# Own-token weights in plain fp32, two matmuls side by side in the array, in a hybrid decoder layer on eight cores

## The chip, the cores and the metric

The program runs on all eight cores of one Trainium2 chip. Every core computes the whole prompt's keys and values for all heads and, for its own 32 prompt tokens and one decode sample of 4 tokens, everything else. No data goes from core to core. The metric is the device time of the slowest core, in microseconds (us). The weights are fp32 and each core reads all of them, so every core moves 232 MB.

## The reference, cut to what matters

One decoder layer: RMSNorm, one input projection, two groups of eight heads (mLSTM and gated DeltaNet, head size 128), an output projection, a residual; then RMSNorm, a SwiGLU FFN of width 5632 and a second residual.

```python
u = rmsnorm(x, norm_pre_mix)                       # 276 positions of 2048
proj = einsum('btd,dc->btc', u, w_in)              # q, k, v, gates of 8 + 8 heads
hm = rmsnorm(mlstm(...), m_norm) * sigmoid(mo)
og = rmsnorm(gdn(conv(gq, gk, gv), ...), g_norm) * silu(gz)
x = x + rmsnorm(concat(hm, og) @ w_out, norm_post_mix)
u = rmsnorm(x, norm_pre_ffn)
g, up = split(u @ w_gate_up)
x = x + rmsnorm((silu(g) * up) @ w_down, norm_post_ffn)
```

Keys and values are needed for all 276 positions. Queries, the gates z and o, the output projection and the FFN are needed for the core's own 36 tokens alone (39 with the convolution's halo). These "own-token" products take the tokens as the stationary operand and stream 512 weight columns.

## The kernel before, in words

**Units.** The weights are cut into 212 units of 1 MB, `[128, 2048]` fp32, which SyncE's queue (L516) loads in the order of use: 64 for the input projection (8 for each head pair: T0, T1, GK, T2, T3, GV, MK, MV), 16 for the output projection, 132 for the FFN (gate and up "gu", down "dn"). T0 to T3 hold the own-token columns (q, z, q, o) of a head, GK, GV, MK and MV the keys and values of all tokens.

**The split.** Every unit is split on chip into two fp32r parts: ScalarE copies `raw` to `whi` (`split_hi`, L444), VectorE writes `raw - whi` into `wlo` (`split_lo` and `split_half`, L450 and L457), which lies where `raw` lay. TensorE then multiplies in fp32r: three matmuls of 276 columns for a 128-row block of GK, GV, MK or MV (`all_tokens`, L864 to L866), and for own tokens two matmuls of 512 columns (`own_tokens`, L860): tokens' high and low halves (rows 0 to 35 and 64 to 99) against `whi`, the high half against `wlo`.

**Slots.** Seven `raw` slots serve the head phase, four `whi` slots every split. Four late slots lie in the room of `u_hl`, the split input, and open when unit 63 (MV of the last head) is done. One more slot and two "states" slots open in the FFN. A load waits until the unit that last sat in its slot is done (`unit_done`), so in the head phase the load of unit n starts when unit n-7 is done.

**Order.** The first head's projections run alone. Then eight rounds follow: in round h TensorE does the attention steps of head h (`ROUNDS`, a written list of steps with the number of parts of projection work of head h+1 between them). One part of a T unit is two 128-row blocks; one unit has two parts. In the last round the parts are those of the output projection. Each step's result passes through ScalarE and VectorE, whose own work (`filling`) is placed by the same part numbers. The FFN takes units as they come, with the SwiGLU of a group (`hidden`) two or so units behind. At the end four PSUM banks are copied to `y_rows`, turned to channels (`to_channels`), normed, added and stored.

**Start.** The order on TensorE is: squares of x (4 parts), gate projections, T0 of head 0, gate rows (`sel`), the rest of head 0, and `token_columns` at the start of round 0.

Of the kernel before, what the change touches and what calls it, by code (L numbers as in the profile page):

```python
# [19 lines left out]
F32 = mybir.dt.float32  # L20
# [6 lines left out]
P = 128  # L27
# [56 lines left out]
def constant_tables():  # L84
# [18 lines left out]
    cols["sel_own"] = ((j[:, None] % HQ) == np.arange(HQ)[None, :]) * 1.0  # L103
# [70 lines left out]
HIDDEN_AT = {i + (2 if g == FG - 1 else 1): g for i, g in HIDDEN_AFTER.items()}  # L174
# [9 lines left out]
RAW_SLOTS, HI_SLOTS = 7, 4  # L184
LATE_RAW = 4


def places(early, late, extra=()):
# [3 lines left out]
    for u in range(UNITS):  # L192
# [3 lines left out]
        if u in extra:  # L196
# [15 lines left out]
HI_AHEAD = HI_SLOTS  # L212
HI_COUNT = {u: u + 1 for u in range(UNITS)}
HI_AT = {u: u % HI_SLOTS for u in range(UNITS)}
HI_BEFORE = {u: u - HI_SLOTS if u >= HI_SLOTS else -1 for u in range(UNITS)}


LO_COUNT = HI_COUNT


OUT_TURN = {u - U_OUT: max(0, 4 * (HI_BEFORE[u] - U_OUT) + 4) for u in range(U_OUT + 3, U_FF + HI_SLOTS - 2)}

# [4 lines left out]
         "w0", 1, "s1", 1, "x1", 2, "w1", 1, "s2", 1, "x2", 2, "w2", 1, "o", "st", "m_st", 2, "ms", "m_tro", 99]  # L227
FIRST_ROUND = ["cols"] + ROUND

LAST_ROUND = [x + (x + 1) // 2 if isinstance(x, int) else x for x in ROUND]  # L230
ROUNDS = [FIRST_ROUND] + [ROUND] * (H - 2) + [LAST_ROUND]
# [17 lines left out]
def build_layer(nc, A, O, rows_d):  # L249
    with ExitStack() as ctx:  # L250
# [11 lines left out]
        whi = [sb(f"whi{i}", [P, 2048], F32R) for i in range(HI_SLOTS)]  # L262
# [4 lines left out]
        raw += [sb(f"raw{RAW_SLOTS + i}", [P, 2048], F32, late_w) for i in range(LATE_RAW)]  # L267
        late_w.close()
        wlo += [sb(f"wlo{RAW_SLOTS + i}", [P, 2048], F32R, late_w) for i in range(LATE_RAW)]
        x_own = sb("x_own", [P, KT, OWN], F32, late_w)  # L270
        late_w.close()
        ctx.enter_context(nc.sbuf_tensor("u_room", [P, max(2 * KT * TU, LATE_RAW * 2048 + KT * OWN)], F32))
        u_own = sb("u_own", [P, KT, 2, HQ], F32R)
        sel_r = sb("sel_r", [2 * HQ, HQ])
        wg = ExitStack()
        wg_raw = sb("wg_raw", [P, KT, 4 * H], F32, wg)
        wg_hi, wg_lo = sb("wg_hi", [P, KT, 4 * H], F32R, wg), sb("wg_lo", [P, KT, 4 * H], F32R, wg)
        wg.close()
        mix = sb("mix", [P, KT, LO + OWN], F32R)
# [11 lines left out]
        valid = sb("valid", [H, 2, TU], F32, j_ctx)  # L291
        j_ctx.close()
# [3 lines left out]
        s_ctx.close()  # L296
        wlo_states = [sb(f"wlo_states{i}", [P, 2048], F32R, s_ctx) for i in range(len(STATES_AT))]
# [6 lines left out]
        rows_b = sb("rows_b", [H, B_W])  # L304
        m_out = sb("m_out", [H, 2])

        def C(name, rows=P):
# [13 lines left out]
        q_rows = m_("q_rows", [2 * HQ, 512])  # L321
# [31 lines left out]
        x_t = sb("x_t", [P, KT, TU], F32, x_ctx)  # L353
        x_ctx.close()
        f_ctx = ExitStack()
        f_ = lambda name, shape, dt=F32: sb(name, shape, dt, f_ctx)
        y_rows = f_("y_rows", [LO + OWN, D])
        u2 = f_("u2", [P, KT, LO + OWN], F32R)
        h_st = f_("h_st", [P, 2, 4, LO + OWN], F32R)
# [3 lines left out]
        fe, fa, fh = f_("fe", [P, 4, OWN]), f_("fa", [P, 4, OWN]), f_("fh", [P, 4, OWN])  # L363
        extra_w = ExitStack()
        raw.append(sb(f"raw{len(raw)}", [P, 2048], F32, extra_w))
        extra_w.close()
        wlo.append(sb(f"wlo{len(wlo)}", [P, 2048], F32R, f_ctx))
        f_ctx.close()
        raw += raw_states
        wlo += wlo_states  # L370
# [17 lines left out]
        a_pool = Steps(sem("a_pool"), "eps sq0 sq1 once zst zcs pads")  # L388
        a_act = Steps(sem("a_act"), "uh0 uh1 uh2 uh3 uo wgh sq2 sq3 ln r ea abs exp ln1 bexp iexp em eg end wl kh")
        a_dve = Steps(sem("a_dve"), "xn0 xn1 xn2 xn3 ulo wgl gates selr z0 z1 z2 z3 li0 li1 yf0 yf1 yf2 an lf lb sp lfv lgv bsc gsc c t8 mx ng msc rown it wlp wls ngg kh0 kh1 kh2 kh3"  # L390
# [25 lines left out]
        f_act = Steps(sem("f_act"), "g e l s hi")
        f_dve = Steps(sem("f_dve"), "u a h lo")
        f_pe = Steps(sem("f_pe"), "sel")
        e_act = Steps(sem("e_act"), "rows0 rows2 sq0 sq1 ln r")
# [6 lines left out]
        def lo_of(u):  # L426
            return lo_done, LO_COUNT[u]
# [10 lines left out]
        def split_hi(act, u):  # L438

            if HI_BEFORE[u] >= 0:  # L440
                act.wait_ge(unit_done, HI_BEFORE[u] + 1)
            for n, (a, b) in enumerate(parts_of(u)):
                act.wait_ge(*arrival(u, n))
                act.activation(whi[HI_AT[u]][:, a:b], raw[RAW_AT[u]][:, a:b], ACT.Copy).then_inc(hi_done, 1)  # L444

        def split_lo(eng, u):

            for n, (a, b) in enumerate(parts_of(u)):
                eng.wait_ge(hi_done, HI_COUNT[u] + n)
                eng.tensor_tensor(wlo[RAW_AT[u]][:, a:b], raw[RAW_AT[u]][:, a:b], whi[HI_AT[u]][:, a:b].bitcast(F32),  # L450
                                  ALU.subtract).then_inc(lo_done, 1)

        def split_half(dve, u, half):

            dve.wait_ge(hi_done, HI_COUNT[u])
            at = slice(1024 * half, 1024 * half + 1024)
            ins = dve.tensor_tensor(wlo[RAW_AT[u]][:, at], raw[RAW_AT[u]][:, at], whi[HI_AT[u]][:, at].bitcast(F32), ALU.subtract)  # L457
            if half:
                ins.then_inc(lo_done, 1)

# [74 lines left out]
        def _(pool):  # L535
# [8 lines left out]
            pool.memset(mix[:, :, OWN:LO].bitcast(F32), 0.0).then_inc(*a_pool.step("once"))  # L544

# [59 lines left out]
            need(pool, (g_dve, H - 1, "mixlo"), (m_dve, H - 1, "mixlo"), (g_act, H - 1, "mixhi"), (m_act, H - 1, "mixhi"))  # L605
            store_states(H - 1)
            pool.memset(u2[:, :, OWN:LO].bitcast(F32), 0.0)
            pool.memset(sums2[:, OWN:LO], 0.0)
            pool.memset(h_st[:, :, :, OWN:LO].bitcast(F32), 0.0).then_inc(ffn_pads, 1)
# [4 lines left out]
        def _(act):  # L614
# [21 lines left out]
            a("uo", u_own[:, :, 0, :], u_hl[:, :, 0, TU - HQ:TU].bitcast(F32), ACT.Copy)  # L636
# [4 lines left out]
            for i in range(HI_SLOTS):  # L641
                split_hi(act, i)
# [4 lines left out]
            split_hi(act, 4)  # L647

            def own_rows(h):

                act.wait_ge(unit_done, 8 * h + T3 + 1)
                need(act, (n_pe, h - 1, "tq"))
                runner(ev, h)("t", q_rows[:, :], psum[0:2 * HQ, 2, :], ACT.Copy, dep=False)
# [41 lines left out]
            split_hi(act, 5)  # L695
# [4 lines left out]
            split_hi(act, 6)  # L700
# [6 lines left out]
            split_hi(act, 7)  # L707
# [4 lines left out]
            split_hi(act, 8)  # L712
# [3 lines left out]
            split_hi(act, 9)  # L716
            swish(0, "v")
            split_hi(act, 10)

            def filling(h):  # L720
# [3 lines left out]
                if h + 1 < H:  # L724
                    todo += [(0, hi(h + 1, T2)), (2, hi(h + 1, T3)), (7, hi(h + 1, GV)), (12, hi(h + 1, MK)), (15, hi(h + 1, MV)),
                             (22, hi(h + 2, T0)), (27, hi(h + 2, T1)), (33, hi(h + 2, GK)),
# [3 lines left out]
                else:  # L730
                    todo += [(OUT_TURN[x], lambda x=x: split_hi(act, U_OUT + x)) for x in OUT_TURN]
# [7 lines left out]
            for h in range(H):  # L739
# [55 lines left out]
                go(PARTS_BEFORE["m_tro"] + 4)  # L795
                g("mixhi", mix[:, H + h, 0:OWN], g_mix[:, :], ACT.Copy, (g_dve, h, "omix"), dep=False)
                m("mixhi", mix[:, h, 0:OWN], m_mix[:, :], ACT.Copy, (m_dve, h, "mix"), dep=False)
# [6 lines left out]
            def squares_of_rows(s, rows_at, at, pe_steps):  # L804

                for n in (0, 2):
                    if rows_at:
                        act.wait_ge(unit_done, UNITS + n)
                    else:
                        need(act, (o_bank, 0, f"b{n}"))  # L810
                    s(f"rows{n}", y_rows[:, 512 * n:512 * n + 512], psum[0:LO + OWN, rows_at + n, :], ACT.Copy, dep=False)
# [8 lines left out]
            for n, half_name in enumerate("ab"):  # L820
                o("uhi" + half_name, half(u2, n)[:, :, 0:OWN], half(zw, n), ACT.Copy, (o_dve, 0, "uw" + half_name), dep=False)
            o("sqx", zsq[:, :, :], x1[:, :, :], ACT.Square, dep=False)
            for u in range(U_FF - 2, U_FF):
                split_hi(act, u + HI_AHEAD)


            for i, (kind, g, j) in enumerate(FF_ORDER):
                u = U_FF + i
                s = runner(f_act, g)
# [9 lines left out]
                if u + HI_AHEAD < UNITS:  # L839
                    split_hi(act, u + HI_AHEAD)  # L840
                if i in HIDDEN_AT:
# [6 lines left out]
                    if gg >= 2:  # L848
                        act.wait_ge(unit_done, down_done(gg - 2))
# [773 lines left out]
```

## Time and profile before

| what | us |
|---|---|
| median of 3 runs | 912.13 (911.38 to 912.6) |
| profiled execution, device time | 913.66 |
| its span on the slowest core (core 0) | 911.9 |
| spans of the other cores | 901.4 to 910.6 |
| TensorE busy | 806.4 (88%) |
| VectorE busy | 686.0 (75%) |
| ScalarE busy | 559.3 (61%) |
| moved by DMA | 232.13 MB, mean 255 GB/s |

The profiled execution takes 1.8 us more than its span, and 1.5 us more than the median. A busy share is a mean over two very different stages: the head phase, to about 450 us, and the stage after it. So it is read by stage. A matmul's row in a timeline shows its length with its way through the array, not its rate; the rate is the distance between the starts of two rows.

### The profile page before, as it was taken

The page shows a single profiled execution, that of the slowest core. Times are in us where ns is not written, and L with a number is a line of the kernel's source. Part 1 is how long each engine was busy: PE and PEld are TensorE (multiplying, and loading weights), DVE is VectorE, ACT ScalarE, POOL GpSimd, SP SyncE. Part 2 cuts the span into 40 slices and gives each one's busy share as a digit, 9 for nine tenths or more (in the row PEclk, how much of TensorE's full clock was granted, in tenths as well). Part 3 has the DMA queues.
Part 4 walks back from the last instruction along what each step waited for, and adds up shares of the span by engine and source line. Part 5 has one row for each costly group of instructions (what it writes and reads, how often), then busy time and mean ns, then how long its engine had stood idle before and what let it go on. Part 6 is the DMA issues. An engine that isn't in the chain of part 4 may idle for free.

```text
span 911.9 us, 12228 instructions; the slowest of 8 cores (901.4 to 911.9 us)
## 1 busy us (share of the span) xinstructions
PE 806.4 (88%) x4548; PEld 586.2 (64%) x4548; DVE 686.0 (75%) x963; ACT 559.3 (61%) x745; POOL 38.6 (4%) x106
## 2 busy tenths in 40 slices
PE   4999999999999999999898769999797787876777
PEld 3698888888888888888774435555354353443445
DVE  4787766777766777767787697989877777778686
ACT  6555455555555556545566468877766666666663
POOL 1002010100101010000100100000000000000000
PEclk9897999999999999999999789999988989889797
DMA  8975456374855647465599999999999999999991
GB/s 270 338 242 155 140 146 234 116 193 143 203 162 154 215 108 210 144 182 167 161 331 346 322 332 344 348 334 340 347 346 331 342 349 345 328 348 344 344 328 53
DMA packets 34475, 232.13 MB, mean 255 GB/s; under 512 B 4552, under 2 KB 4944, under 8 KB 7280
## 3 DMA queue, kind: packets, MB, share of 16 engines
q1 hardware_dynamic: 32752, 226.86, 74.9%
q0 software_dynamic: 1376, 3.85, 3.0%
q8 instruction: 37, 0.61, 0.3%
q10 hardware_dynamic: 288, 0.63, 0.2%
q14 instruction: 22, 0.18, 0.1%
HBM read 228.84 MB, written 2.49 MB: 254 GB/s over the span
## 4 chain that ended last, share of the span: by engine, by line
PE 54%; DMA 24%; DVE 12%; ACT 5%; issue 3%; SPq 1%; ACTq 0%; DVEq 0%
PE psum L860 31%; DMA raw<-in_w_down 14%; PE psum L864 9%; DVE wlo L450 8%; DMA raw<-in_w_gate_up 7%; PE psum L866 7%; PE psum L865 7%; ACT whi L444 3%; DMA raw<-in_w_in 2%; ACT sg L624 1%; DVE wlo_states L450 1%; ACT fe L624 1%; DVE wlo L457 1%; PE psum L979 0%; DVE zw L1200 0%
## 5 line engine op out<-in xcount | busy, mean ns | idle before, releaser
L444 ACT ACTIVATE whi<-raw 128x2048 fp32r<-128x2048 f32 (+1 forms) x197 | 367.8, 1882 | 152.2 <-PE psum L860 50.2
L450 DVE TENSOR_TENSOR wlo<-raw,whi 128x2048 fp32r<-128x2048 f32 (+1 forms) x126 | 277.6, 2236 | 37.9 <-ACT whi L444 37.7
L860 PE MATMUL psum<-whi,u 128*100 128x512 f32 x352 | 147.8, 420 | 45.5 <-DVE wlo L450 21.6
L457 DVE TENSOR_TENSOR wlo<-raw,whi 128x1024 fp32r<-128x1024 f32 x142 | 169.5, 1216 | 7.6 <-ACT whi L444 7.6
L864 PE MATMUL psum<-u_hl,whi 128*128 128x276 f32 x512 | 162.9, 318 | 0.0
L866 PE MATMUL psum<-u_hl,wlo 128*128 128x276 f32 x512 | 150.1, 293 | 0.0
L865 PE MATMUL psum<-u_hl,whi 128*128 128x276 f32 x512 | 149.7, 292 | 0.0
L860 PEld LDWEIGHTS psum<-whi,u 128*100 128x100 f32 x352 | 60.0, 170 | 112.6 <-DVE wlo L450 63.2
L860 PE MATMUL psum<-wlo,u 128*36 128x512 f32 x304 | 123.3, 406 | 0.0
L864 PEld LDWEIGHTS psum<-u_hl,whi 128*128 128x128 f32 x512 | 98.2, 192 | 8.2 <-issue 4.6
L865 PEld LDWEIGHTS psum<-u_hl,whi 128*128 128x128 f32 x512 | 98.7, 193 | 0.4
L866 PEld LDWEIGHTS psum<-u_hl,wlo 128*128 128x128 f32 x512 | 98.3, 192 | 0.0
L860 PE MATMUL psum<-whi,h_st 128*100 128x512 f32 x176 | 80.9, 460 | 15.3 <-DVE wlo L450 13.9
L860 PE MATMUL psum<-wlo,h_st 128*36 128x512 f32 x152 | 67.3, 443 | 0.0
L860 PEld LDWEIGHTS psum<-whi,h_st 128*100 128x100 f32 x176 | 34.0, 193 | 48.6 <-DVE wlo L450 24.0
L860 PE MATMUL psum<-whi,u_own 128*78 128x512 f32 x128 | 56.6, 442 | 0.0
L1200 DVE COPY pb<-psum 128x144 f32<-128x144 f32 (+2 forms) x48 | 14.5, 302 | 51.3 <-PE psum L860 51.1
L860 PE MATMUL psum<-wlo,u_own 128*39 128x512 f32 x128 | 52.2, 408 | 0.0
L450 DVE TENSOR_TENSOR wlo_states<-raw_states,whi 128x2048 fp32r<-128x2048 f32 x18 | 41.0, 2289 | 11.0 <-ACT whi L444 11.0
L444 ACT ACTIVATE whi<-raw_states 128x2048 fp32r<-128x2048 f32 x18 | 34.3, 1912 | 20.9 <-PE psum L860 9.1
L860 PEld LDWEIGHTS psum<-wlo,u 128*36 128x36 f32 x304 | 35.1, 116 | 17.8
L860 PE MATMUL psum<-cst,gu_rows 100*128 100x36 f32 x176 | 27.1, 319 | 12.8 <-issue 12.8
(264 smaller groups left out, 1028.1 us busy)
## 6 DMA issues: line engine op xcount, KB each, us to landing
raw<-in_w_gate_up SPq DMA_DIRECT2D x76, 1024.0 KB, 29.8
raw<-in_w_in SPq DMA_DIRECT2D x64, 1024.0 KB, 6.5
raw<-in_w_down SPq DMA_DIRECT2D x37, 1024.0 KB, 32.4
raw<-in_w_out SPq DMA_DIRECT2D x16, 1024.0 KB, 11.5
raw_states<-in_w_gate_up SPq DMA_DIRECT2D x12, 1024.0 KB, 32.4
raw_states<-in_w_down SPq DMA_DIRECT2D x6, 1024.0 KB, 31.1
x_t<-in_x_t SPq DMA_DIRECT2D x4, 552.0 KB, 10.3
bcast<-gate_rows POOLq DMA_DIRECT2D x8, 202.5 KB, 6.3
```

The source lines that it names most:

```text
L444: act.activation(whi[HI_AT[u]][:, a:b], raw[RAW_AT[u]][:, a:b], ACT.Copy).then_inc(hi_done, 1)
L450: eng.tensor_tensor(wlo[RAW_AT[u]][:, a:b], raw[RAW_AT[u]][:, a:b], whi[HI_AT[u]][:, a:b].bitcast(F32), ALU.subtract).then_inc(lo_done, 1)
L457: ins = dve.tensor_tensor(wlo[RAW_AT[u]][:, at], raw[RAW_AT[u]][:, at], whi[HI_AT[u]][:, at].bitcast(F32), ALU.subtract)
L624: act.activation(out, in_, fn, **kw).then_inc(*own.step(name))
L860: return pe.matmul(out, a, b, start=start, stop=stop, skip_group_check=True)
L864: pe.matmul(out, w_high, u_hl[:, k, 0, :], start=start, stop=False)
L865: pe.matmul(out, w_high, u_hl[:, k, 1, :], start=False, stop=False)
L866: return pe.matmul(out, w_low, u_hl[:, k, 0, :], start=False, stop=stop)
L1200: op(*args, **kw).then_inc(*own.step(name))
```

## The change

**Own tokens unsplit.** T units, the output projection and the FFN are no longer split. `own_tokens` is one plain fp32 matmul that reads `raw`. Even numbers (blocks, banks, halves) write PSUM rows 0 to 35, odd ones rows 64 to 99, so two that follow each other use different halves of the array's columns. `u_own`, `mix`, `u2` and `fh` hold plain fp32 tokens; the high and low copies of them, and the instructions that made them, go. Only GK, GV, MK and MV are split (32 of the 212 units).

**Slots.** 12 instead of 7 `raw` slots, 2 instead of 4 `whi` slots, and 6 instead of 4 late slots (the two `whi` slots become weight slots once unit 63 is done).

**Start.** T0 and T1 of head 0 run ahead of the gate projections; the gate rows come in the middle of GK (part 8), `token_columns` in the middle of MV (part 36). ScalarE's splits of GK and GV stand ahead of the `ln` and `r` of the input norm in its queue.

**Rounds.** Two parts move to behind `o` and `st`. In the last round one number counts half units (two banks) and not banks.

**End.** The last unit's four quarters signal by `e_bank`; a quarter's matmul waits for that quarter's landing.

```diff
-HIDDEN_AT = {i + (2 if g == FG - 1 else 1): g for i, g in HIDDEN_AFTER.items()}
+HIDDEN_AT = {i + 1: g for i, g in HIDDEN_AFTER.items()}
-RAW_SLOTS, HI_SLOTS = 7, 4
-LATE_RAW = 4
+SEL_AT, COLS_AT = 8, 36
+RAW_SLOTS, HI_SLOTS = 12, 2
+LATE_RAW = 4 + HI_SLOTS
+SPLIT = [8 * h + i for h in range(H) for i in (GK, GV, MK, MV)]
+HI_BEFORE = {u: SPLIT[n - HI_SLOTS] if n >= HI_SLOTS else -1 for n, u in enumerate(SPLIT)}
...
-         "w0", 1, "s1", 1, "x1", 2, "w1", 1, "s2", 1, "x2", 2, "w2", 1, "o", "st", "m_st", 2, "ms", "m_tro", 99]
-LAST_ROUND = [x + (x + 1) // 2 if isinstance(x, int) else x for x in ROUND]
+         "w0", 1, "s1", 1, "x1", 2, "w1", 1, "s2", 1, "x2", 2, "w2", 1, "o", 1, "st", 1, "m_st", 2, "ms", "m_tro", 99]
+LAST_ROUND = [(x + 1) // 2 if isinstance(x, int) else x for x in ROUND]
...
# ScalarE, start
-            for i in range(HI_SLOTS):
-                split_hi(act, i)
+            split_hi(act, GK)
+            split_hi(act, GV)
             need(act, (a_pool, 0, "eps"))
             a("ln", r_all[:, :], psum[:, 3, 0:TU], ACT.Ln, (a_pe, 0, "ss"), scale=1.0 / KT, bias=eps)
             a("r", r_all[:, :], r_all[:, :], ACT.Exp, scale=-0.5)
-            split_hi(act, 4)
...
# TensorE
-            def own_tokens(bank, x, n, unit, at, start, stop):
-                mm(psum[0:LO + n, bank, :], x[:, 0:LO + n], w_hi(unit, at, at + 512), start, False)
-                return mm(psum[0:n, bank, :], x[:, 0:n], w_lo(unit, at, at + 512), False, stop)
+            def own_tokens(n, bank, tokens, unit, at, start, stop):
+                rows = slice(LO * (n % 2), LO * (n % 2) + tokens.shape[1])
+                return mm(psum[rows, bank, :], tokens, raw[RAW_AT[unit]][:, at:at + 512], start, stop)
...
-            for q in range(3):
-                squares(q)
...
+            for q in range(2):
+                squares(q)
+            for part in range(DONE[T1]):
+                unit_part(0, part)
...
+            for part in range(DONE[T1], DONE[MV]):
+                if part == SEL_AT:
+                    gate_rows()
+                if part == TQ_AT:
+                    transpose_own(0)
+                if part == COLS_AT:
+                    token_columns()
+                unit_part(0, part)
...
-                pe.wait_ge(*lo_of(u))
+                pe.wait_ge(*arrival(u, 0))
...
                     for n in range(4):
                         if n and u == UNITS - 1:
-                            ins.then_inc(unit_done, 1)
-                            lo, count = lo_of(u)
-                            pe.wait_ge(lo, count + n)
-                        ins = own_tokens(4 + n, h_st[:, g % 2, j, :], OWN, u, 512 * n, ...)
+                            pe.wait_ge(*arrival(u, n))
+                        ins = own_tokens(n, 4 + n, fh[:, g % H_ST, j, :], u, 512 * n, ...)
+                        if u == UNITS - 1:
+                            ins.then_inc(*e_bank.step(f"b{n}"))
```

## Rows read from the trace of the kernel before

**Rows 1.** The page's second part: DMA share, in tenths, in 40 equal slices.

```profile
DMA  8975456374855647465599999999999999999991
```

**Rows 2.** Busy time by stretch: stretch, us; PE, PEld, DVE, ACT, POOL; clock, DMA share, GB/s.

```profile
200.00:300.00 100.00, 99.51 (x704) 85.35 (x703) 70.58 (x162) 59.01 (x122) 7.07 (x20) 0.98 0.63 172
420.00:440.00 20.00, 19.76 (x153) 17.60 (x152) 15.10 (x33) 11.40 (x30) 1.57 (x5) 1.00 0.40 120
...
500.00:850.00 350.00, 280.45 (x1114) 157.80 (x1113) 285.08 (x178) 238.77 (x178) 2.29 (x6) 0.91 1.00 340
```

**Rows 3.** Timeline of SyncE's queue (start, length, loads); last-round end on the chain.

```profile
361.94 36.79 SPq L516 DMA_DIRECT2D raw<-in_w_in  x6
401.61 46.82 SPq L516 DMA_DIRECT2D raw<-in_w_out  x7
...
448.94 19.50 SPq L516 DMA_DIRECT2D raw<-in_w_out  x9
```

```profile
503.50 0.38 DVE mix L1200 x2
```

**Rows 4.** Instruction groups by shape on ScalarE and VectorE: count, busy us, mean ns.

```profile
L444 ACT ACTIVATE whi<-raw 128x2048 fp32r<-128x2048 f32 x193 | 365.7, 1908 | 152.2 <-PE psum L860 50.2 <-PE psum L866 43.0 <-DMA raw<-in_w_gate_up 35.1
```

```profile
L450 DVE TENSOR_TENSOR wlo<-raw,whi 128x2048 fp32r<-128x2048 f32 x122 | 275.2, 2287 | 37.9 <-ACT whi L444 37.7
```

**Rows 5.** TensorE's timeline, 200 to 206 us: a T unit's eight matmuls, first and next step.

```profile
202.08 0.46 PE L860 MATMUL psum<-whi,u_own 128*78 128x512 f32 x1
202.38 0.39 PE L860 MATMUL psum<-wlo,u_own 128*39 128x512 f32 x1
...
204.00 0.71 PE L860 MATMUL psum<-tinv,nat 128*128 128x64 f32 x6
```

**Rows 6.** TensorE's timeline, 26.9 to 29 us: the squares of x, four fp32 matmuls.

```profile
27.02 2.02 PE L860 MATMUL psum<-x_t,cst 128*128 128x276 f32 x8
```

**Rows 7.** TensorE's timeline, 118.6 to 119.4 us: step x2, two fp32 matmuls between projection parts.

```profile
118.52 0.29 PE L865 MATMUL psum<-u_hl,whi 128*128 128x276 f32 x1
118.65 0.28 PE L866 MATMUL psum<-u_hl,wlo 128*128 128x276 f32 x1
118.86 0.30 PE L860 MATMUL psum<-chunk,kn 128*32 128x128 f32 x1
118.87 0.38 PE L860 MATMUL psum<-states,kn 128*4 128x128 f32 x2
119.00 0.27 PE L860 MATMUL psum<-chunk,kn 128*32 128x128 f32 x1
119.20 0.39 PE L864 MATMUL psum<-u_hl,whi 128*128 128x276 f32 x1
```

**Rows 8.** The start: SyncE's queue, the states' load and its time to landing (last column).

```profile
12.79 2.42 SPq L499 DMA_DIRECT2D states<-in_states  x1
```

```profile
states<-in_states SPq DMA_DIRECT2D x1, 1028.0 KB, 23.3
```

**Rows 9.** The start: timelines of ScalarE (first row) and TensorE.

```profile
30.10 0.47 ACT L624 ACTIVATE r_all<-psum,eps_c 128x276 f32<-128x276 f32 x1
```

```profile
32.92 3.20 PE L860 MATMUL psum<-gates,cst 32*8 32x276 f32 x8 [2.02 <-DVE gates L1200]
...
69.04 7.22 PE L860 MATMUL psum<-cst,col_src 8*128 8x8 f32 x42
76.83 1.43 PE L860 MATMUL psum<-sq,cst 128*128 128x328 f32 x2 [0.57 <-DVE cols L1200]
```

**Rows 10.** The end: timelines of TensorE and ScalarE.

```profile
890.19 0.63 PE L860 MATMUL psum<-whi,h_st 128*100 128x512 f32 x1 [3.44 <-DVE wlo L450]
...
900.89 0.40 PE L860 MATMUL psum<-wlo,h_st 128*36 128x512 f32 x1
901.12 4.24 PE L860 MATMUL psum<-cst,y_rows 100*128 100x36 f32 x32
```

```profile
892.31 4.00 ACT L444 ACTIVATE whi<-raw 128x2048 fp32r<-128x2048 f32 x5 [0.88 <-DMA raw<-in_w_down]
```

More of the change, by code:

```diff
@@ L261, in build_layer @@
         wlo = [sb(f"wlo{i}", [P, 2048], F32R) for i in range(RAW_SLOTS)]
-        whi = [sb(f"whi{i}", [P, 2048], F32R) for i in range(HI_SLOTS)]
+        hi_w = ExitStack()
+        whi = [sb(f"whi{i}", [P, 2048], F32R, hi_w) for i in range(HI_SLOTS)]
+        hi_w.close()
+        raw += [sb(f"raw{RAW_SLOTS + i}", [P, 2048]) for i in range(HI_SLOTS)]
         proj = ExitStack()
@@ L459, in split_half, with side @@
                 ins.then_inc(lo_done, 1)
+        def side(n):
+            return slice(LO * (n % 2), LO * (n % 2) + OWN)
         def w_hi(u, a, b):
@@ L806, in squares_of_rows @@
                 for n in (0, 2):
[L807 to L811, printed above, removed]
+                    need(act, (e_bank if rows_at else o_bank, 0, f"b{n}"))
+                    s(f"rows{n}", y_rows[:, 512 * n:512 * n + 512], psum[side(n), rows_at + n, :], ACT.Copy, dep=False)
                 for n in range(2):
@@ L819, in _ @@
             o("r", zr[:, :], zr[:, :], ACT.Exp, scale=-0.5)
[L820 to L824, printed above, removed]
+            o("sqx", zsq[:, :, :], x1[:, :, :], ACT.Square, (o_dve, 0, "xb"), dep=False)
             for i, (kind, g, j) in enumerate(FF_ORDER):
                 u = U_FF + i
-                s = runner(f_act, g)
                 if i == 5:
@@ L879, in squares @@
                 return ins
-            for q in range(3):
-                squares(q)
-            need(pe, (a_dve, 0, "wgl"))
-            for k in range(KT):
-                if k % 4 == 0:
-                    need(pe, (a_dve, 0, f"xn{k // 4}"))
-                ins = all_tokens(psum[0:4 * H, 7, 0:TU], wg_hi[:, k, :], wg_lo[:, k, :], k, k == 0, k == KT - 1)
-            ins.then_inc(*a_pe.step("gates"))
-            squares(3).then_inc(*a_pe.step("ss"))
             def unit_part(h, part):
@@ L913, in unit_part @@
                     ins.then_inc(unit_done, 1)
+            for q in range(2):
+                squares(q)
+            for part in range(DONE[T1]):
+                unit_part(0, part)
+            need(pe, (a_dve, 0, "wgl"))
+            for k in range(KT):
+                if k % 4 == 0:
+                    need(pe, (a_dve, 0, f"xn{k // 4}"))
+                ins = all_tokens(psum[0:4 * H, 7, 0:TU], wg_hi[:, k, :], wg_lo[:, k, :], k, k == 0, k == KT - 1)
+            ins.then_inc(*a_pe.step("gates"))
+            squares(2)
+            squares(3).then_inc(*a_pe.step("ss"))
             def transpose_own(h):
@@ L1119, in _ @@
                         continue
-                    for part in range(part, min(part + x, 4 * (KT - 2) if last else DONE[MV])):
+                    for part in range(part, min(part + x, 2 * (KT - 2) if last else DONE[MV])):
                         if last:
-                            out_part(part // 4, part % 4)
+                            out_part(part // 2, part % 2)
                         else:
@@ L1214, in _ @@
                 ins.then_inc(*a_dve.step(f"xn{q}"))
-            need(dve, (a_act, 0, "uo"))
-            a("ulo", copy, u_own[:, :, 1, :], u_hl[:, :, 1, TU - HQ:TU].bitcast(F32))
             need(dve, (a_act, 0, "wgh"))
             a("wgl", tt, wg_lo[:, :, :], wg_raw[:, :, :], wg_hi[:, :, :].bitcast(F32), ALU.subtract, dep=False)
-            for n in range(HI_SLOTS):
-                split_lo(dve, n)
+            split_lo(dve, GK)
             dve.wait_ge(small_in, 16 * SMALL)
@@ L1349, in filling @@
                         todo += [(0, lo(1, GK, 0)), (2, lo(1, GK, 1))]
-                else:
-                    todo += [(OUT_TURN[x] + 1 + 2 * half, lambda x=x, half=half: split_half(dve, U_OUT + x, half))
-                             for x in OUT_TURN if x < KT for half in range(2)]
                 todo.sort(key=lambda x: x[0])
@@ L1505, in _ @@
             o("sum3", copy, sums2[:, LO:LO + OWN], sums2[:, 0:OWN])
-            for u in range(U_FF + 3, U_FF + HI_AHEAD):
-                split_lo(dve, u)
             for i, (kind, g, j) in enumerate(FF_ORDER):
```

275 lines of the change are left out of this document (112 added, 163 removed).

## The prediction

> **What bounds the kernel now.** I read the page's DMA strip first [rows 1]. It is at 9 tenths or more from the 21st slice to the next to last, and after the start between 3 and 8 tenths before that: two stages. Then the table by stretch [rows 2]. In the head phase (200 to 300 us) TensorE is busy 99.5% at a clock of 0.98, while DMA moves 172 GB/s of some 340. From 500 to 850 us the DMA engines are at 1.00 and 340 GB/s, TensorE at 80%. So the head phase goes at TensorE's pace, and what follows at the pace of the weight stream: a 1 MB unit (1.049 MB) each 1.049/340 = 3.08 us; with the other loads between them I take 3.1.
>
> The third view is SyncE's queue [rows 3]. Seven loads of the output projection are issued one at a time over 46.8 us, the last at about 448.4, each behind a unit that TensorE finishes. Nine follow from 448.94 on, and from there the stream never stops. In the stretch before it (420 to 440 us) the DMA share is 0.40 [rows 2]: DMA had time but no slots. The end is therefore: the moment when unit 63 is done (448.4), plus the units that are not yet loaded then, at 3.1 us each, plus what follows the last landing.
>
> **The change, part by part.** The sum is made in the profiled execution, 913.66 us; the runs' median, 912.13, is 1.5 lower, and the forecast is given against it. Under 0.2% (1.8 us) this kernel's runs can't be told from no change.
>
> *Slots: -15.5.* A load waits for the unit 7 before it now, for the unit 12 before it after the change. When unit 63 is done, units up to number 70 are requested now, up to 75 then. The five extra loads go into the head phase's idle DMA time: about half of the 46.8 us are free by the strip's 5 and 5 in slices 19 and 20 [rows 1], and five units need 15.5. The stream then has 5 units less to do after 448 us: 5 x 3.1 = 15.5. That holds if it doesn't run dry later. With 18 slots, load 82 + k waits for unit 64 + k, the k-th of the output projection. It is due at about 448.4 + 6 + 3.1 (6 + k) = 473 + 3.1 k; the last round lasts 56 us now (448 to the last `mix` at 503.9 [rows 3]), in which 14 of the 16 units are used, so unit 64 + k is done near 452 + 4 k. At k = 13 that is 504 against 513: it holds, with 9 us in hand.
>
> *Splits: nothing in the stream.* 180 of 212 splits go: at 1.91 us on ScalarE and 2.29 on VectorE [rows 4], 344 and 412 us of work. Neither engine sets a stage: in the FFN a unit costs each of them less than the 3.1 us of its load, and in the head phase both are hidden under TensorE's 99.5%. It pays at the end alone.
>
> *End: -5.* Now the last quarter unit is split at about 896 (the last of five splits that end at 896.3), so it has landed near 895, and TensorE is behind: it waited until 890.19 for VectorE and does its last own matmul at 900.89 [rows 10]. After the change nothing stands between landing and matmul, and `hidden` of the last group comes six units earlier than the matmuls that need it. Each fp32 matmul is two records. One of 276 columns takes (2.02 - 0.15)/8 = 0.234 us [rows 6] (0.15 is what a matmul's row, 0.39, exceeds the mean spacing, 1.92/8 = 0.24 [rows 5]); 512 columns take 0.434, a matmul 0.87 us. The last one starts 0.1 us after landing and takes 0.87 where the last fp32r took 0.24. Gain: 900.9 - 895.0 - 0.1 - 0.6 = 5.2. At half clock the last pair and the 32 transposes (4.24 us now, partly at half clock already) cost up to 3 more. I take 5; bounds 2 and 5.5.
>
> *Head phase, TensorE's work: +1 over seven rounds.* A T unit now: 8 matmuls in 204.00 - 202.08 = 1.92 us [rows 5], 0.96 a part. After: a part is two fp32 matmuls in two column halves. The trace has such a pair: step x2 multiplies two different weights (32 and 4 columns) with 128 columns each, into neighbouring rows. Its four records start at 118.86, 118.87, about 118.98 (the second of the x2) and 119.00: the two matmuls run side by side, 0.24 us for four records that take 0.107 each, 0.43 in a row [rows 7]. So I take 0.87 + 0.02 for a part: 8 x (0.96 - 0.89) = 0.56 us gained in a head. Against it stand the switches between a whole array and halves: into x2 0.21 where the spacing is 0.13, out of it 0.20 where the stream is 0.11, and the first matmul behind is 0.1 longer [rows 7]: 0.09 into, 0.19 out of. A round has five runs of T parts; all five pay the way out, two pay a way in that they didn't pay (the others stand behind steps in part of the array), one pays it no more: 5 x 0.19 + 0.09 = 1.04. Net +0.5 a round. From it goes what TensorE now waits for ScalarE and VectorE inside a round, at most its 0.5 idle us in 100 [rows 2], some 0.25 a round, which lighter engines may save. I take +0.15, seven rounds +1. Bounds: -2.5 (no cost on the way out to small steps, all waits gone) and +5.
>
> The Trainium skill, page TensorEngine Tiling (Array Packing), section Key Properties, says that a change of tiling mode drains TensorE, which speaks against this edit; the trace agrees, at the 0.09 to 0.19 us above, and by the rule the sum has the same sign there.
>
> *Start: +3.* Now `ln` of the norm runs at 30.10 and the gate rows start at 32.92 [rows 9]. After the change ScalarE's split of GV stands ahead of `ln`, in order. GV is the sixth unit, the next load behind the states, which land at 12.79 + 23.3 = 36.1 [rows 8]; 3.1 later, at 39.2, GV is there. So `ln` waits for 39.2 + 1.9, the gate rows start at 41.1 + 0.95 + 0.45 = 42.5, 9.6 later. TensorE fills a part of it: T1 (1.9 us) and half of GK (24 matmuls at 0.13 [rows 7], 3.1), which stand behind the gate rows now, are done by then. Behind the gate rows hangs a chain on ScalarE and VectorE to the splits of MK and MV, less two splits of 2.29 that it has now. By the lengths that the same instructions have now I put MV's low part at 68.5, an estimate, MV from there, `token_columns` (42 records, 7.2 us at mixed clock [rows 9], 5.5 at full) in its middle: round 0 at 80, against 76.83. Bounds: -1 and +6. All of it delays unit 63.
>
> Sum: -15.5 - 5 + 1 + 3 = -16.5: 897.2 in the profiled execution, 895.6 against the median. I give 895.5; with the terms' bounds together 887 to 904.
>
> **The rivals.**
>
> *The two halves don't run side by side at 512 columns.* Then a unit takes 4 x 0.87 = 3.48 us, above the 3.1 of its load, and TensorE bounds all stages: 28 T units in seven rounds, 28 x (3.48 - 1.92) = +44 before unit 63; 16 units of the output projection, up to +25; then 132 FFN units at 3.48, 459, from about 520 + 44 + 20 = 584, and 11 for the end: near 1055. Slower by 16%. It decides at small overlap: the gain of 16.5 is gone when a part takes 0.3 us more, as a round has 8 parts and seven rounds count. For it: x2 has 128 columns and a narrow tile. Against it: its four records overlap fully, and an fp32 record takes two array passes for a column, so two streams ask no more than one fp32r stream.
>
> *The halves overlap only with the neighbour's record.* If matmuls start strictly in order, the records run as A, A' with B, B': a pair alone takes three records, 1.30, two pairs five, 2.17. A round has three runs of two parts and two of one: 3 x 2.17 + 2 x 1.30 = 9.1 against 7.1, so +2 a round, +14 over seven: near 909.5; with a part of it 900 to 909. In x2 the second tile's first record starts ahead of the first tile's second, 0.01 after the first [rows 7], which speaks against it.
>
> The Trainium skill, page TensorE: Matmul & The Clock Gate, section Part 3, states that matmuls start and end in strict program order; this rival is that rule at work, and rows 7 don't show it. The same section's 2.38 for three column tiles would be, as an estimate from that page, 1.6 for two, or 12 us over the rounds.
>
> *The extra loads don't lead.* The last round goes slower, or TensorE's idle time before the FFN, so that slots are late and the stream stops: of the 15.5 a part is lost. All lost: 911, only the end's gain less the start's loss.
>
> *TensorE at half clock through the FFN.* It has 1.8 us of work in each 3.1. At half clock a unit takes 3.48, above the load. Now the clock is 0.91 there [rows 2] and comes back each time. If it stayed low: +0.38 a unit, +50: about 945. Against it: at 3.48 TensorE is busy without a gap, and in such stretches the clock is at 0.98 [rows 2].
>
> **How the numbers follow.** Forecast (halves side by side, stream from 448 + 4 on): 0.64, 887 to 904. Halves overlapping in part: 0.14, 900 to 909. Extra loads lost in part or whole: 0.09, 900 to 911. No overlap: 0.07, near 1055. Half clock: 0.03. Better than the bounds (the start and the rounds both gain): 0.03. The range 885 to 909 holds the first two and most of the third, and leaves out less than 2 in 10. Faster: 0.64 + 0.14 + 0.03 + most of 0.09 = 0.88; same 0.02; slower 0.10.
>
> **What would show it.** Right: rows of two own-token records start within 0.05 us of each other, a pair each 0.87; 12 loads of the output projection are issued one at a time before unit 63 is done; DMA share 1.00 from there on without a gap; unit 63 done 1 to 9 us later than 448; about 12 us from the last landing to the end. Start: ScalarE idle to about 39 us, then `ln`; gate rows at 42. Wrong: TensorE over 95% busy in the FFN and DMA below 1.00 (no overlap, or half clock); rounds longer than 54 us (switches or partial overlap); a stop of the stream between 470 and 530 us (slots late).

## The result and the profile after

The changed kernel takes 937.56 us (median of 4 runs, 931.26 to 969.67) against 911.77 (911.38 to 912.6) of the kernel before beside it: ratio 1.0252 [1.0212, 1.0293], 2.5% slower. The forecast was 895.5, 885 to 909. The ratios here compare undisturbed executions alone, so one may differ from the quotient of the medians beside it.

In the profiled execution cores 0 and 1 run at a lower granted clock for a while (last section). So I read core 5 (span 926.1), which does not. The page's strip, of the slowest core, answers to [rows 1]:

```profile
PE   4799999999999998999989989976666766766665
DMA  9996426336363462644637999999999999999994
```

The two stages are still there, but the second begins at the 23rd slice and not at the 21st. The busy times by stretch on core 5 answer to [rows 2]; the stretches lie 20 us later, the second is 40 us long:

```profile
220.00:320.00 100.00, 93.02 (x648) 74.52 (x647) 52.17 (x137) 39.28 (x100) 6.30 (x20) 0.98 0.49 157
440.00:480.00 40.00, 37.29 (x274) 30.93 (x273) 17.47 (x48) 14.01 (x38) 1.18 (x5) 1.00 0.36 132
520.00:870.00 350.00, 257.74 (x1211) 74.77 (x1209) 23.41 (x52) 22.70 (x57) 1.65 (x4) 0.98 1.00 340
```

The reader is to see a contradiction: VectorE fell from 70.6 to 52.2 us in 100 and ScalarE from 59.0 to 39.3, and yet TensorE, 99.5 busy before, now idles 7 us in 100. In the third stretch DMA is at 1.00 and 340 GB/s, as forecast, and TensorE is busy 74%, short of the 95% that the forecast named as a sign of being wrong.

SyncE's queue on core 5 answers to [rows 3]:

```profile
394.84 90.67 SPq L504 DMA_DIRECT2D raw<-in_w_out  x12
485.55 0.43 SPq L512 DMA_DIRECT2D x_own<-in_x_own  x1
486.03 2.56 SPq L504 DMA_DIRECT2D raw<-in_w_out  x4
```

Twelve loads of the output projection lead, as forecast; `x_own`, which waits for unit 63, is issued at 485.55, where 449 to 457 was expected (for the slowest core). So the loss lies ahead of unit 63. I read in each core's trace when units 7, 15 and 63 are done (end of head 0's and head 1's projections, end of the head phase). Medians over the eight cores, us, all kernels of this study:

| kernel | unit 7 | unit 15 | a round, mean of six | unit 63 | from it to the end | span |
|---|---|---|---|---|---|---|
| before | 67.5 | 129.4 | 52.6 | 445.2 | 461.2 | 907.2 |
| changed | 84.2 | 143.4 | 57.3 | 486.7 | 440.7 | 927.5 |
| e1 four high slots | 82.8 | 136.0 | 52.4 | 450.6 | 448.1 | 898.1 |
| e2 GV later | 83.5 | 139.5 | 55.5 | 472.4 | 440.8 | 913.8 |
| e3 norm first | 75.8 | 135.5 | 57.5 | 480.0 | 440.1 | 921.0 |
| e4 one half | 86.2 | 148.3 | 62.3 | 522.2 | 575.5 | 1097.6 |
| e5 four slots, old places | 81.9 | 141.4 | 57.5 | 486.2 | 448.1 | 934.1 |
| e6 = e1 + e3 | 75.1 | 128.3 | 52.4 | 442.8 | 448.3 | 891.1 |
| e7 three slots | 75.2 | 128.4 | 52.4 | 442.9 | 443.6 | 886.4 |
| e8 seven early slots | 74.6 | 127.8 | 52.5 | 442.5 | 457.2 | 900.1 |

After unit 63 the change gains 461.2 - 440.7 = 20.5, the -15.5 - 5 of the sum. The landing of the last weights, read in each core's trace too, parts the two: from unit 63 to it 445.5 before and 429.6 after the change (-15.9), from it to the end 16.0 and 11.3 (-4.7). Ahead of unit 63 the change loses 486.7 - 445.2 = 41.5, where the sum had 1 + 3.

**Where a round loses.** TensorE's waits between units 15 and 63, six rounds, on core 5 (us in total, times, longest), in the kernel before, in the changed one and in e1 (below):

```profile
PE psum L860 <- ACT chunk L624: 1.5, 6, 0.3
```

```profile
PE psum L822 <- ACT chunk L608: 12.2, 6, 2.0
PE psum L822 <- DVE tinv L1173: 6.7, 6, 1.1
PE psum L822 <- DVE chunk L1173: 2.7, 4, 0.7
```

```profile
PE psum L822 <- ACT chunk L608: 1.4, 6, 0.2
```

That is 0.25 us a round before, 3.6 in the changed kernel and 0.24 in e1. I laid TensorE's order of one round of before beside the same round after. With a wait, three gaps differ: ahead of step p1 (a T unit and the wait behind it, 1.94 before, 3.03 after), ahead of x1 (1.24 before, 3.04 after) and, in some rounds, ahead of x2 (0.93 and 1.67). Without a wait, the stretch ahead of p2, or that between x1 and s2, is some 1.3 longer in some rounds: there TensorE runs at the lower clock. On core 5 it does so for 17 us in the six rounds, at half the speed, so it loses 17 / 2 / 6 = 1.4 us a round. Each time it starts at or right behind a wait at x1 or p1. One such stretch (busy times, then clock, DMA share and GB/s), 2 us behind the wait at p1 that ends at 376.07:

```profile
378.30:381.70 3.40, 3.40 (x17) 3.37 (x17) 1.07 (x3) 0.36 (x2) 0.00 (x0) 0.50 0.80 287
```

In e1, without these waits, the clock is 1.00 in all six rounds. Why it falls is not shown: the kernel before, whose waits are as short as e1's, has a mean of 0.989 there. Waits and clock, 3.6 - 0.24 + 1.4 = 4.8, make up the 4.9 us between the changed kernel's rounds and e1's.

Now the waits one by one. First x1, TensorE's timeline, in the kernel before and in the changed one:

```profile
220.60 0.49 PE L860 MATMUL psum<-chunk,kn 128*128 128x128 f32 x2 [0.24 <-ACT chunk L624]
```

```profile
294.29 0.49 PE L822 MATMUL psum<-chunk,kn 128*128 128x128 f32 x2 [2.04 <-ACT chunk L608]
```

The bracket is the idle time ahead of it and what ended it: ScalarE's `chunk`. ScalarE's timeline in the changed kernel says why:

```profile
291.80 0.47 ACT L608 ACTIVATE sg<-sg 128x318 f32<-128x318 f32 x1
292.18 1.89 ACT L430 ACTIVATE whi<-raw 128x2048 fp32r<-128x2048 f32 x1
293.98 0.26 ACT L608 ACTIVATE chunk<-psum 128x128 f32<-128x128 f32 x1
```

`chunk` is step s1's way out of PSUM. The split of MV, which `filling` issues at part 25, stands right ahead of it. The result of s1 lies ready and ScalarE copies a weight first. Next p1, in the timelines of ScalarE, of VectorE and of TensorE:

```profile
257.13 1.90 ACT L430 ACTIVATE whi<-raw 128x2048 fp32r<-128x2048 f32 x1
```

```profile
259.06 1.23 DVE L441 TENSOR_TENSOR wlo<-raw,whi 128x1024 fp32r<-128x1024 f32 x1 [1.46 <-ACT whi L430]
260.20 0.45 DVE L1173 SCALAR_TENSOR_TENSOR nat<-psum,dec 128x292 f32<-128x292 f32 x1
```

```profile
258.84 1.92 PE L822 MATMUL psum<-raw,u_own 128*39 128x512 f32 x8
261.87 0.83 PE L822 MATMUL psum<-tinv,nat 128*128 128x64 f32 x6 [1.12 <-DVE tinv L1173]
```

GV's copy at part 0 takes until 259.03; VectorE waits 1.46 us for it, does the first half of the low part, and only then `nat`, from which p1's operand comes. The T unit (8 records, the changed kernel's answer to [rows 5]) covers 1.9 us of it, 1.12 are left. At x2 it is VectorE, by its timeline: the second half of MV's low part and a convolution step stand ahead of the `chunk` that x2 waits for.

```profile
296.11 1.21 DVE L441 TENSOR_TENSOR wlo<-raw,whi 128x1024 fp32r<-128x1024 f32 x1
297.24 1.59 DVE L1173 SCALAR_TENSOR_TENSOR y<-stage,convw,y 128x279 f32<-128x279 f32 x3
298.75 0.34 DVE L1173 SCALAR_TENSOR_TENSOR chunk<-chunk,bcast,psum 128x128 f32<-128x128 f32 x1
```

**The start**, timelines of ScalarE and of TensorE on core 5, answers to [rows 9]:

```profile
38.48 1.91 ACT L430 ACTIVATE whi<-raw 128x2048 fp32r<-128x2048 f32 x1 [11.42 <-DMA raw<-in_w_in]
40.29 0.47 ACT L608 ACTIVATE r_all<-psum,eps_c 128x276 f32<-128x276 f32 x1
```

```profile
41.92 3.84 PE L822 MATMUL psum<-gates,cst 32*8 32x276 f32 x8 [5.15 <-DVE gates L1173]
45.70 0.60 PE L826 MATMUL psum<-u_hl,whi 128*128 128x276 f32 x1
...
71.09 6.03 PE L822 MATMUL psum<-cst,col_src 8*128 8x8 f32 x42
82.12 0.71 PE L822 MATMUL psum<-sq,cst 128*128 128x328 f32 x2
```

ScalarE waits for GV, `ln` follows at 40.29, the gate rows at 41.92 (42.5 forecast), round 0 at 82.12 (80 forecast; 76.83 on the slowest core before). As a median of the cores round 0 begins at 84.0, and before at 74.4. TensorE waits 5.15 us for the gate rows and has the lower clock behind that.

**The end**, TensorE's timeline on core 5, answers to [rows 10]; no split is left between the last landing and the matmul.

```profile
911.30 4.67 PE L822 MATMUL psum<-raw,fh 128*36 128x512 f32 x16 [0.78 <-DMA raw<-in_w_down]
915.90 3.76 PE L822 MATMUL psum<-cst,y_rows 36*128 36x36 f32 x32
```

### The profile page after: what moved, and what is told of

It is laid out like the page before. It is cut to its first block, busy times and chain, and to the rows that moved or that the text cites. A ratio compares the mean times of both kernels' runs of the same rounds, so it can differ in the third digit from the quotient of the medians.

```text
span 941.6 us, 11484 instructions; the slowest of 8 cores (923.9 to 941.6 us)
## 1 busy us (share of the span) xinstructions
PE 786.9 (84%) x4548; PEld 468.7 (50%) x4548; DVE 281.2 (30%) x712; ACT 218.1 (23%) x532; POOL 32.6 (3%) x103
## 4 chain that ended last, share of the span: by engine, by line
PE 49%; DMA 38%; ACT 5%; DVE 4%; issue 3%; SPq 2%; DVEq 0%
PE psum L822 25%; DMA raw<-in_w_down 22%; DMA raw<-in_w_gate_up 14%; PE psum L826 9%; PE psum L828 7%; PE psum L827 7%; ACT whi L430 3%; DMA raw<-in_w_in 2%; ACT sg L608 1%; ACT sq L608 1%; DVE wlo L441 1%; DVE tinv L1173 0%; SPq L487 0%; PE psum L951 0%; DVE uinv L1173 0%
## 5 line engine op out<-in xcount | busy, mean ns | idle before, releaser
L822 PE MATMUL psum<-raw,u 128*36 128x512 f32 x656 | 157.0, 610 | 70.2 <-DMA raw<-in_w_gate_up 65.9
L822 PEld LDWEIGHTS psum<-raw,u 128*36 128x36 f32 x656 | 34.9, 114 | 188.8 <-DMA raw<-in_w_gate_up 120.1
L822 PE MATMUL psum<-raw,fh 128*36 128x512 f32 x304 | 72.1, 598 | 24.8 <-DMA raw<-in_w_down 24.8
L441 DVE TENSOR_TENSOR wlo<-raw,whi 128x1024 fp32r<-128x1024 f32 x56 | 67.6, 1218 | 32.7 <-ACT whi L430 32.7
L822 PE MATMUL psum<-raw,u_own 128*39 128x512 f32 x256 | 66.5, 632 | 0.0
L430 ACT ACTIVATE whi<-raw 128x2048 fp32r<-128x2048 f32 x32 | 60.8, 1898 | 16.3 <-DMA raw<-in_w_in 16.3
L822 PEld LDWEIGHTS psum<-tinv,nat 128*128 128x128 f32 (+3 forms) x256 | 30.1, 172 | 28.1 <-DVE tinv L1173 15.1
L822 PE MATMUL psum<-tinv,nat 128*128 128x64 f32 (+3 forms) x256 | 34.8, 257 | 6.7 <-DVE tinv L1173 6.6
L822 PE MATMUL psum<-raw,mix 128*36 128x512 f32 x128 | 32.6, 603 | 0.2 <-DVE dec L1173 0.2
L822 PE MATMUL psum<-pb,uinv 128*128 128x64 f32 (+2 forms) x224 | 29.6, 252 | 0.0
```

The lines of the kernel that those rows point to most:

```text
L430: act.activation(whi[HI_AT[u]][:, :], raw[RAW_AT[u]][:, :], ACT.Copy).then_inc(hi_done, 1)
L822: return pe.matmul(out, a, b, start=start, stop=stop, skip_group_check=True)
```

## The experiments

Theory A: a round got longer because, with two high slots, ScalarE's and VectorE's splits stand at other places among the steps' own work (MV's split needs GV's slot, which is free from part 24 on, and runs at part 25; it ran at part 15 before. GV's runs at part 0 and ran at part 7; no slot forced that, as e2 keeps part 7 with two), and the start got longer because `ln` stands behind a split that waits for a load. Theory B: it is TensorE's own cost, the column halves and the switches between them. More rivals stand with the runs.

**e1: four high slots and the old places.** Two of the early slots are given back for it.

```diff
-RAW_SLOTS, HI_SLOTS = 12, 2
+RAW_SLOTS, HI_SLOTS = 10, 4
...
# ScalarE, filling
-todo += [(0, hi(h + 1, GV)), (DONE[GK] + 1, hi(h + 1, MK)), (DONE[GV] + 1, hi(h + 1, MV)), ...
+todo += [(7, hi(h + 1, GV)), (12, hi(h + 1, MK)), (15, hi(h + 1, MV)), ...
-    todo += [(DONE[MK] + 1, hi(h + 2, GK))]
+    todo += [(33, hi(h + 2, GK))]
...
# VectorE, filling: parts of the two halves
-(h + 1, GV, (2, 4)), (h + 1, MK, (15, 18)), (h + 1, MV, (26, 28)), (h + 2, GK, (35, 37))
+(h + 1, GV, (11, 12)), (h + 1, MK, (14, 18)), (h + 1, MV, (21, 22)), (h + 2, GK, (35, 99))
```

> Edit: ten early weight slots and four high slots (the same room), and the splits of GV, MK, MV and the next GK go back to the parts of the round that the kernel before gave them. Theory A (places: with two high slots the splits that remain stand right ahead of steps of the attention chain in the queues of ScalarE and VectorE, MV's copy ahead of the step s1 above all, and TensorE waits there): a round at full clock goes from 57 back to about 52 us, unit 63 is done some 31 us earlier, two early slots less cost 2 x 3.1 = 6; median near 912, no slower than before by more than 0.5%. Theory B (the fp32 pairs and the switches between whole array and halves make the rounds longer): rounds stay at 57, median near 943.

Measured: 902.44 us (901.78 to 915.95), ratio to before 0.989 [0.9848, 0.9933]; near 912 was expected. A round takes 52.4 us, no longer than before. TensorE's row for x1 (core 1) and the busy times of 200 to 300 us:

```profile
274.77 0.49 PE L822 MATMUL psum<-chunk,kn 128*128 128x128 f32 x2 [0.24 <-ACT chunk L608]
```

```profile
200.00:300.00 100.00, 99.52 (x710) 79.07 (x709) 55.58 (x145) 41.48 (x108) 8.37 (x20) 1.00 0.52 169
```

The wait at x1 is 0.24 again, TensorE 99.5% busy. All own-token matmuls still run in halves and switch as often: B falls as the cause of the rounds.

**e2: GV's split alone.** GV is split at part 7 again, with two high slots.

```diff
-todo += [(0, hi(h + 1, GV)), ...
+todo += [(7, hi(h + 1, GV)), ...
...
-((h + 1, GV, (2, 4)), ...
+((h + 1, GV, (11, 12)), ...
```

> Edit: only the split of GV moves, on ScalarE from part 0 to 7, on VectorE from parts 2 and 4 to 11 and 12; two high slots stay. Theory A: the run of T0 parts ahead of step p1 shrinks from 3.0 to about 2.0 us, and the waits at x1, w1 and s2 stay (1.8 and 0.7): about 1 us a round, 7 over the rounds, median near 930. Theory B: no change beyond 0.2%.

Measured: 925.1 us (915.82 to 935.27), ratio 1.0047 [1.0029, 1.0064]. A round takes 55.5, 1.8 less than in the changed kernel (about 1 was expected), round 0 some 3 less. TensorE's rows of one round (core 3), p1 and x1:

```profile
255.41 0.83 PE L822 MATMUL psum<-tinv,nat 128*128 128x64 f32 x6
...
287.81 0.49 PE L822 MATMUL psum<-chunk,kn 128*128 128x128 f32 x2 [2.04 <-ACT chunk L608]
```

The wait at p1 is gone, the one at x1 stands. So each wait belongs to one split. What e1 has beyond e2, 55.5 - 52.4 = 3.1 a round, is put down to MV's place, as the waits that go are those at x1 and x2; but e1 also has more high slots (e5 takes these apart), moves MK's copy and first half by a part, and a half of GK's low part. 1.8 + 3.1 make up the whole 4.9, the clock's part included.

**e3: the norm ahead of GV's split.** The split stands behind `ea` on ScalarE, its low part behind `yf2` on VectorE.

```diff
             split_hi(act, GK)
-            split_hi(act, GV)
...
             a("ea", a_neg[:, :], bias8[:, 3:4], ACT.Exp, dep=False)
+            split_hi(act, GV)
```

> Edit: at the start ScalarE does the two steps of the input norm ahead of the split of GV, and VectorE takes GV's low part behind the gate rows' first five steps. Theory A (the norm waits for GV's landing and holds the gate chain back): gate rows start near 36 instead of 42.5, TensorE's idle 6 us in GK goes, round 0 begins 7 to 9 us earlier, median near 929. Theory C (the token columns in the middle of MV and the low clock behind them cost the start): gate rows earlier, but round 0 at most 3 us earlier, median near 935.

Measured: 924.51 us (921.98 to 936.87), ratio 1.0111 [1.0049, 1.0174]; near 929 was expected. ScalarE and TensorE on core 5:

```profile
32.69 0.49 ACT L608 ACTIVATE r_all<-psum,eps_c 128x276 f32<-128x276 f32 x1 [5.86 <-PE psum L822]
...
39.37 1.92 ACT L430 ACTIVATE whi<-raw 128x2048 fp32r<-128x2048 f32 x1 [5.63 <-DMA raw<-in_w_in]
```

```profile
35.59 2.02 PE L822 MATMUL psum<-gates,cst 32*8 32x276 f32 x8
```

The gate rows run 6.3 us earlier, TensorE does not wait for them, and they take 2.02 us and not 3.84. Unit 7 is done at 75.8 and not at 84.2, unit 15 at 135.5 and not at 143.4: the start's order cost 7.9 us. The rounds stay as long as in the changed kernel.

**e4: one half of the array for all own tokens.** This puts the forecast's rival without overlap into the kernel. It leaves rows 64 to 102 of the T units' PSUM bank unwritten, and the step behind them still reads those rows, so its values are not the layer's; the own-token matmuls are as many and as large as in the changed kernel.

```diff
-            return slice(LO * (n % 2), LO * (n % 2) + OWN)
+            return slice(0, OWN)
...
-                rows = slice(LO * (n % 2), LO * (n % 2) + tokens.shape[1])
+                rows = slice(0, tokens.shape[1])
...
-                        ins = own_tokens(k, 2, u_own[:, k, :], n, 512 * j, k < 2, k >= KT - 2)
+                        ins = own_tokens(k, 2, u_own[:, k, :], n, 512 * j, k == 0, k == KT - 1)
```

> Edit: all own-token matmuls of the changed kernel go into the same half of the array's columns, one behind the other; the rest is unchanged. Theory A and the forecast (pairs run side by side): a T part goes from 0.87 to 1.74 us, a round gets 7 longer, an FFN unit takes 3.5 us, above its load, and the FFN is bound by TensorE: about 1120. Rival (pairs do not overlap in the changed kernel, which is why it is slow): no change, about 938.

Measured: 1102.96 us, a single run without an interval (about 1120 expected). A round is 62.3, 5.0 longer than in the changed kernel and not 7: the wait at p1 is gone, covered by the longer T unit. TensorE's FFN units (the first row holds two units), here and in the changed kernel, both on core 5:

```profile
852.04 7.06 PE L822 MATMUL psum<-raw,fh 128*36 128x512 f32 x16
```

```profile
887.30 1.91 PE L822 MATMUL psum<-raw,fh 128*36 128x512 f32 x8
```

Less the 0.15 us of the way through the array, a record takes (7.06 - 0.15)/16 = 0.43 us in one half and (1.91 - 0.15)/8 = 0.22 in two. The halves do run side by side, fully, at 512 columns; both overlap rivals fall. The Trainium skill, page TensorE: Matmul & The Clock Gate, section Part 3, says that matmuls start and end in strict program order; these rows do not show the limit on such pairs that the rival made of it.

**e5: four high slots, the changed kernel's places.** Slots or places?

```diff
-RAW_SLOTS, HI_SLOTS = 12, 2
+RAW_SLOTS, HI_SLOTS = 10, 4
```

> The changed kernel with 10 early raw slots and 4 high slots, all splits left at the parts at which the changed kernel issues them. Nothing of the computation is left out. Theory A (the place of a split in ScalarE's and VectorE's order is what lengthens a round; more high slots help only because they allow an earlier place): rounds stay near 57.2 us, unit 63 is done near 485, and two slots less add 6 to what follows: spans near 930, 930 to 935 us. Rival B (the number of high slots itself frees TensorE, whatever the place): rounds of 52.4 us, unit 63 near 450, 902 us as with four high slots and early places.

Measured: 938.46 us (936.92 to 942.24), ratio 1.0275 [1.0247, 1.0303], 930 to 935 expected; a round 57.5. TensorE's rows of one round on core 3:

```profile
260.72 0.83 PE L822 MATMUL psum<-tinv,nat 128*128 128x64 f32 x6 [1.12 <-DVE tinv L1173]
...
294.67 0.49 PE L822 MATMUL psum<-chunk,kn 128*128 128x128 f32 x2 [2.04 <-ACT chunk L608]
```

Both waits are back, to the hundredth. It is the place of the split, not the number of slots: e5 and e1 have the same slots, differ in the places alone, and take 57.5 and 52.4 a round.

**e6: e1 and e3 together.** The edits are those shown above.

```diff
-RAW_SLOTS, HI_SLOTS = 12, 2
+RAW_SLOTS, HI_SLOTS = 10, 4
...
             a("ea", a_neg[:, :], bias8[:, 3:4], ACT.Exp, dep=False)
+            split_hi(act, GV)
```

> Four high slots with the early places, and the norm's reciprocal ahead of GV's split at the start, together. Nothing is left out. Theory A (both failed steps, the rounds' +32 and the start's +11, come from the order of the splits and add up): unit 15 done near 128 to 129 us as in the kernel before, rounds of 52.4, unit 63 near 443, 445 us after it: spans of 886 to 892 and a time near 893 us. Rival C (the start's gain is used up inside round 0, by loads or by VectorE's chain): near 901 us as with four high slots alone.

Measured: 906.26 us (893.33 to 926.3), ratio 0.978 [0.9756, 0.9804]. Unit 15 is done at 128.3, unit 63 at 442.8 (443 expected), 448.3 from there (445 expected). The two causes add up to within 1.1: 486.7 to 442.8 is 43.9, against 36.1 by e1 and 6.7 by e3 alone, 42.8.

**e7: three high slots and eleven early ones**, else as e6.

```diff
-RAW_SLOTS, HI_SLOTS = 10, 4
+RAW_SLOTS, HI_SLOTS = 11, 3
```

> As the run before, with 11 early raw slots and 3 high slots, the splits at the same places. Nothing is left out. Theory A with the slots term at 3.1 us each: rounds of 52.4 as with four high slots, one unit less to stream after unit 63, 3.1 us faster than the run before: near 890 us. Rival D (four high slots are needed to keep the rounds short): rounds of 54 to 56 us, 900 to 915 us.

Measured: 892.98 us (891.41 to 893.93), ratio 0.9769 [0.9751, 0.9788]: 2.3% faster than before. Rival D falls, the rounds stay at 52.4. That it beats e6 is not shown: the intervals overlap; the medians of the profiled spans are 4.7 apart, 3.1 expected. SyncE's queue on core 3 and p1's row on core 1:

```profile
373.04 71.20 SPq L504 DMA_DIRECT2D raw<-in_w_out  x11
444.28 0.43 SPq L512 DMA_DIRECT2D x_own<-in_x_own  x1
```

```profile
237.73 0.83 PE L822 MATMUL psum<-tinv,nat 128*128 128x64 f32 x6
```

**e8: seven early slots**, as many as before, else as e6.

```diff
-RAW_SLOTS, HI_SLOTS = 10, 4
+RAW_SLOTS, HI_SLOTS = 7, 4
```

> As the run with four high slots and the norm first, but with 7 early raw slots instead of 10, as many as the kernel before has. Nothing is left out. With the slots term of the forecast (3.1 us for each slot): 9.3 us slower than that run, near 902 us; unit 63 at the same time, three units more to stream after it. Rival E (early slots are worth nothing, since the stream of weights has idle time before the feed-forward stage anyway): within 2 us of it.

Measured: 905.86 us (904.52 to 921.38), ratio 0.9901 [0.9877, 0.9925]; against e6's 0.978 that is 0.0121 x 914.7 (the median of before beside both) = 11 us slower, 9.3 expected. Unit 63 is done at 442.5, as in e6; from there it takes 457.2 and not 448.3, 8.9 for three slots. Rival E falls. SyncE's queue on core 3 shows the seven:

```profile
395.65 47.16 SPq L504 DMA_DIRECT2D raw<-in_w_out  x7
442.85 0.43 SPq L512 DMA_DIRECT2D x_own<-in_x_own  x1
```

## Why the prediction was wrong, point by point

*Slots: right.* -15.5 forecast; from unit 63 to the landing of the last weights it is -15.9. From e8 (seven early slots) to the changed kernel (twelve) the stage after unit 63 shortens by 457.2 - 440.7 = 16.5, 3.3 for each slot.

*End: right.* -5 forecast, bounds 2 and 5.5; from the last landing to the end it is -4.7. With equal numbers of early slots, before and e8, the stage after unit 63 takes 461.2 and 457.2: -4.0.

*Overlap of the halves: right.* 0.87 a pair forecast; by the rows under e4 a pair, four records of 0.22, takes 0.88. In the changed kernel's trace the first two records of a pair start 0.01 us apart (604.91 and 604.92 on core 5).

*Head phase, TensorE's work: this step failed.* It had +1 over seven rounds, bounds -2.5 to +5. Measured: six rounds of 57.3 and not 52.6 make +28, and round 0 takes 59.3 from its first row to unit 15 and not 54.9, +4: some 32 us. The term counted TensorE's own instructions, and it took for its waits on ScalarE and VectorE at most the 0.25 us a round of before, "which lighter engines may save". They rose to 3.6, and the lower clock in the same rounds costs 1.4 more.

The count itself was good, though not as the total says. With the splits at their old places (e1) a round is 52.4, 0.2 below before, where +0.15 was forecast. But before's mean clock of 0.989 costs it 0.6 of its 52.6 us, and e1's is 1.00. Without that, e1's round is 0.4 longer; the sum had +0.5 for work and switches. The 0.24 of waits at x1 was not saved. That e1's rounds are no longer than before's is thus the clock's doing, for which the sum had no term.

The step failed as it looked at the load of ScalarE and VectorE and not at their order. The change's lines in `filling` move GV's split from part 7 to part 0 and MV's from part 15 to part 25, so that they stand ahead of the instructions on which TensorE waits in steps p1 and x1. These lines are not in the excerpt of the change; the diff under e1 turns them back. The step "Splits: nothing in the stream" priced the 180 splits that go, and nobody the 32 that stay and move. The Trainium skill, page PSUM — Partial Sum Buffer, section Engine vs sequencer instructions, says that ScalarE's and VectorE's queues are strictly first in, first out; the traces agree, with 2.04 us at x1 and 1.12 at p1.

A price could have been had: a copy takes 1.91 us [rows 4], and where it stands right ahead of a step's way out, the step is later by up to that. MV's split at part 25 costs 1.8 of 1.91 at x1 alone.

*Start: the mechanism right, the size low.* +3 forecast, bounds -1 to +6. Round 0 begins 84.0 - 74.4 = 9.6 us later, outside the bounds. e3 shows 7.9 us for the split ahead of `ln`, and e6 with both edits is 1.1 ahead of before at unit 15. The chain to the gate rows was right to 0.6 us. What was left out is that TensorE, after 5.15 us without work, runs the gate rows and part of GK at the lower clock; the gate rows alone take 3.84 us and not 2.02 as in e3. How the rest of the shortfall divides is not shown.

*The rivals.* None was the case. The sum's other side was given to TensorE (no overlap, half clock), and no rival was a wait on an engine that gets lighter. One sign of being wrong came, rounds longer than 54 us, but not for the reason given with it, switches or partial overlap: e1 has the same halves and switches, and its rounds take 52.4.

## What to carry to other kernels

When a change makes buffers fewer, ask first not what work goes but where the work that stays must now stand: for each moved instruction name the one behind it on its in-order queue and who waits for that. An engine at 40% busy can still cost 5 us a round, if two 1.9 us copies stand ahead of results that the bounding engine needs. Here one buffer more (three and not two) let every split of the rounds stand where TensorE waits no longer than before; together with the norm ahead of GV's split at the start it turned 2.5% slower into 2.3% faster.

## What the runs showed of the hardware

After a wait of 5.15 us at the start TensorE's granted clock is 0.52 between 40 and 50 us on core 5, the lower of its two levels (1.2 GHz), and the eight gate-row records take 3.84 us; in e3, without that wait, they take 2.02 at a clock of 1.00.

In the profiled execution of the changed kernel the granted clock between 60 and 200 us has a mean of 0.78 on core 1 and of 0.95 on core 5, and 0.98 and 0.97 from 220 to 380 us. The rows of core 1, then those of core 5:

```profile
60.00:200.00 140.00, 134.66 (x829) 110.59 (x828) 67.09 (x177) 48.81 (x119) 7.93 (x27) 0.78 0.48 159
```

```profile
60.00:200.00 140.00, 131.95 (x910) 109.22 (x908) 72.54 (x193) 54.18 (x131) 11.07 (x37) 0.95 0.52 170
```

Unit 63 is done 14 us later on core 1 than on core 5 (499.4 and 485.2). That is not what makes the rounds long: the six other cores have the 57 us rounds too.
